# Softmax rows divided by their sums on ScalarE instead of VectorE, in a transformer layer kernel

**Profile.** One profiled execution on the slowest core, in us unless ns is written; L12 is line 12 of the kernel. 1 busy time (PEld: TensorE's weight loads), 2 busy tenths in 40 slices (PEclk: granted clock), 3 DMA queues, 4 the chain that ended last, 5 costly groups with the idle time before them and its releaser, 6 DMA issues.

```text
span 1166.3 us, 14625 instructions
## 1 busy us (share of the span) xinstructions
PE 1154.3 (99%) x5442; PEld 955.9 (82%) x5442; DVE 556.9 (48%) x900; ACT 420.2 (36%) x686; POOL 32.6 (3%) x49
## 2 busy tenths in 40 slices
PE   9999999999999999999999999999999999999997
PEld 8888888888888778888898887779888888888886
DVE  3533333343338588774785733356433333343325
ACT  4312212332225377543453544345221221233222
POOL 3000000000001011000000000000000000000000
PEclk9999999999999999999999999999999999999999
DMA  8532232232322222242153441132323223232211
GB/s 297 195 108 90 90 108 90 93 124 90 103 78 79 84 91 82 82 145 84 63 180 97 149 134 55 37 107 92 127 90 108 90 90 108 90 118 98 90 36 73
DMA packets 33563, 120.85 MB, mean 104 GB/s; under 512 B 3900, under 2 KB 3916, under 8 KB 33264
## 3 DMA queue, kind: packets, MB, share of 16 engines
q1 hardware_dynamic: 30528, 109.07, 27.7%
q0 software_dynamic: 2992, 11.19, 2.8%
HBM read 118.13 MB, written 2.11 MB: 103 GB/s over the span
## 4 chain that ended last, share of the span: by engine, by line
PE 97%; DVE 1%; ACT 0%; issue 0%; DVEq 0%; POOL 0%; POOLq 0%
PE ps L435 30%; PE ps L437 30%; PE ps L436 30%; PE ps L867 1%; PE ps L857 1%; PE ps L452 1%; PE ps L657 1%; PE ps L678 1%; PE ps L729 1%; PE ps L745 1%; PE ps L650 0%; PE ps L586 0%; PE ps L649 0%; PE ps L839 0%; DVE lg L1512 0%
## 5 line engine op out<-in xcount | busy, mean ns | idle before, releaser
L1312 DVE TENSOR_TENSOR wlo<-raw,whi 128x1024 fp32r<-128x1024 f32 x196 | 239.4, 1226 | 387.0 <-ACT whi L896 386.0
L435 PE MATMUL ps<-xth,whi 128*128 128x512 f32 (+1 forms) x924 | 357.7, 387 | 0.0
L437 PE MATMUL ps<-xth,wlo 128*128 128x512 f32 (+1 forms) x924 | 353.1, 382 | 0.0
L436 PE MATMUL ps<-xtl,whi 128*128 128x512 f32 (+1 forms) x924 | 352.9, 382 | 0.0
L896 ACT ACTIVATE whi<-raw 128x1024 fp32r<-128x1024 f32 (+1 forms) x204 | 207.0, 1037 | 153.0 <-PE ps L437 141.8
L436 PEld LDWEIGHTS ps<-xtl,whi 128*128 128x128 f32 x924 | 173.8, 188 | 33.9 <-issue 1.0
L437 PEld LDWEIGHTS ps<-xth,wlo 128*128 128x128 f32 x924 | 173.7, 188 | 33.9
L435 PEld LDWEIGHTS ps<-xth,whi 128*128 128x128 f32 x924 | 173.8, 188 | 33.7 <-issue 1.0
L435 PE MATMUL ps<-whi,hhi 128*128 128x512 f32 x480 | 189.4, 395 | 0.0
L437 PE MATMUL ps<-whi,hlo 128*128 128x512 f32 x480 | 186.9, 389 | 0.0
L436 PE MATMUL ps<-wlo,hhi 128*128 128x512 f32 x480 | 186.8, 389 | 0.0
(11 more groups left out here) (173 smaller groups left out, 950.6 us busy)
## 6 DMA issues: line engine op xcount, KB each, us to landing
raw<-in_units SPq DMA_DIRECT2D x204, 512.0 KB, 3.3
gb<-in_ln_g POOLq DMA_DIRECT2D x4, 512.0 KB, 4.1
gb<-in_ln_b POOLq DMA_DIRECT2D x4, 512.0 KB, 5.4
xn<-in_x POOLq DMA_DIRECT2D x4, 512.0 KB, 12.1
wb<-in_bias_by_key POOLq DMA_DIRECT2D x8, 256.0 KB, 3.0
out<-xn SPq DMA_DIRECT2D x8, 256.0 KB, 2.1
gsp<-g_rows POOLq DMA_DIRECT2D x1, 1024.0 KB, 4.7
memn<-in_mem_cols POOLq DMA_DIRECT2D x1, 1024.0 KB, 6.0
```

Of the source, the lines that this page charges most:

```text
L435: mm(dst, lh, rh, start=start, stop=False)
L436: mm(dst, lh, rl, start=False, stop=False)
L437: return mm(dst, ll, rh, start=False, stop=stop)
L1312: v.tensor_tensor(wlo[c % SPL][:, :], raw[c % RAW][:, :], whi[c % SPL][:, :].bitcast(F32), ALU.subtract).then_inc(lo_done, 1)
```

**Starting point.**

| what | value |
|---|---|
| median of 3 runs | 1168.4 us (1168.21 to 1168.5) |
| the profiled execution | 1168.23 us |
| its span | 1166.3 us |
| PE, DVE, ACT busy | 1154.3, 556.9, 420.2 us |
| PE's share of the chain that ended last | 97% |
| stage of the attention steps | about 408 to 505 us |

**Task.**

```python
p = jnp.exp(logits - mx)
s = jnp.sum(p, -1)
o = jnp.einsum('bhrnqk,bhrnke->bhrnqe', p, vv) / s[..., None]
lse = mx[..., 0] + jnp.log(s)
...
wts = jax.nn.softmax(jnp.stack(lses, 0), axis=0)
return jnp.sum(wts[..., None] * jnp.stack(outs, 0), 0)
```

**Patch.** The multiplication of the probabilities by the reciprocal of their row sum moves from VectorE to ScalarE, as a copy with a scale for each row. VectorE keeps the reciprocal and signals it. ScalarE's copy of step n-1 stands directly ahead of the exponential of step n; the last one stands behind a tanh of the convolution.

```diff
--- before.py
+++ after.py
@@ -280,6 +280,7 @@
         lg_done = sem("lg_done")
         p_done = sem("p_done")
         tr_done = sem("tr_done")
+        rinv_done = sem("rinv_done")
         p_scaled = sem("p_scaled")
         p_hi_done = sem("p_hi_done")
         p_lo_done = sem("p_lo_done")
@@ -1091,6 +1092,11 @@
                 fn(lg[n % 3][:, 0:w], lg[n % 3][:, 0:w], ACT.Exp, bias=nmax[:, n:n + 1], scale=-1.0,
                    accum_out=rsum[:, n:n + 1]).then_inc(p_done, 1)
 
+            def scale_p(n):
+                w = (n % NB + 1) * P
+                act.wait_ge(rinv_done, n + 1)
+                fn(lg[n % 3][:, 0:w], lg[n % 3][:, 0:w], ACT.Copy, scale=rinv[:, n:n + 1]).then_inc(p_scaled, 1)
+
             def p_hi(n):
                 h, i = divmod(n, NB)
                 act.wait_ge(tr_done, n + 1)
@@ -1125,10 +1131,13 @@
                     conv_tile(1)
                 if n % 4 == 1:
                     split(U_QK + 2 + n // 4 + AHEAD)
+                if n >= 1:
+                    scale_p(n - 1)
                 probs(n)
                 if n == 2:
                     exp_min()
             conv_tanh(0)
+            scale_p(NA - 1)
 
             def vm_block(b):
                 ready = (grp_done, 3 + b + 1) if b < 3 else (unit_used, U_VM + 4)
@@ -1513,12 +1522,9 @@
                                        scale=-1.0, scalar=MAX_F32, op0=ALU.add, op1=ALU.min,
                                        accum_out=nmax[:, n:n + 1]).then_inc(lg_done, 1)
 
-            def scale_p(n):
-                w = (n % NB + 1) * P
+            def invert_sum(n):
                 dve.wait_ge(p_done, n + 1)
-                step.link(v.reciprocal(rinv[:, n:n + 1], rsum[:, n:n + 1]))
-                v.tensor_scalar(lg[n % 3][:, 0:w], lg[n % 3][:, 0:w], rinv[:, n:n + 1], None, ALU.mult)\
-                    .then_inc(p_scaled, 1)
+                v.reciprocal(rinv[:, n:n + 1], rsum[:, n:n + 1]).then_inc(rinv_done, 1)
 
             def p_lo(n):
                 dve.wait_ge(p_hi_done, n + 1)
@@ -1558,7 +1564,7 @@
             for n in range(NA):
                 logits(n)
                 if n >= 1:
-                    scale_p(n - 1)
+                    invert_sum(n - 1)
                 if n >= 2:
                     p_lo(n - 2)
                 if n == 2:
@@ -1576,7 +1582,7 @@
                     k_lo(p, m)
                 if n == 29:
                     conv(0)
-            scale_p(NA - 1)
+            invert_sum(NA - 1)
             silu(0)
             p_lo(NA - 2)
             conv(1)
```

**Estimate beforehand.** The prediction took TensorE to bound the stage that the change touches. Its terms, +3.2 + 2.7 - 2.5 = +3.4 us, taken as 3, gave 1171.4 us, range 1168 to 1175.

**Effect.** The kernel now needs 0.57% more time.

| what | before | after |
|---|---|---|
| median | 1168.31 us (1168.17 to 1168.5) | 1175.62 us (1174.73 to 1175.96) |
| ratio to before | 1 | 1.0057, 95% interval 1.0045 to 1.0069 |
| the profiled execution, its span | 1168.23 us, 1166.3 us | 1175.96 us, 1173.4 us |
| DVE, ACT busy | 556.9, 420.2 us | 546.1, 434.7 us |
| PE's share of the chain that ended last | 97% | 96% |

By the medians the kernel became 7.3 us slower; by the ratio it is 6.7 us (5.3 to 8.1). VectorE was relieved of 10.8 us and ScalarE got 14.5 us. The first lines are waits of the kernel after in its attention stage, 404 to 512 us (waiter, releaser, total us, times, longest); the second of them answers to the earlier trace rows.

What follows compares the result with a forecast made beforehand.

Steps and rivals of the forecast that it cites:

- What could be won: Attention stage: TensorE's transposes wait 4.6 + 0.5 = 5.1 us for scaled probabilities, all that faster scaling could win.
- The split steps: Steps with a weight split ahead of ScalarE's copy: about 0.4 us of new wait, 8 times, 3.2 us.
- The key steps: Steps with part copy and key copies ahead of ScalarE's copy: 0.9 us more wait, 3 times, 2.7 us.
- The gain: Transposes' present waits: about 2.5 us, half of them, should go, as VectorE reaches its other work sooner.
- The sum: Whole kernel: +3.2 + 2.7 - 2.5 = +3.4 us, taken as 3 since late transposes let ScalarE catch up.
- Its two costs: New transpose waits for ScalarE's copy: 3.2 us behind weight splits and 2.7 us behind key copies.
- The strongest way to the other side: ScalarE's idle time absorbs copies, VectorE delivers earlier, most of 5.1 us goes: about 1165 us; chance of faster 0.1.

**Why the prediction was right in direction and too small.**

**The main cause.** The change made the kernel 7.3 us slower by the medians (6.7 by the ratio) because the next transpose now waits for a copy that stands in ScalarE's program order behind long work, a weight split or part and key copies, where VectorE could scale earlier. TensorE, which bounds the attention stage, starts its matmuls 0.42 to 0.46 us later at each of seven rows behind a weight split (3.1 us) and 1.04 us later at each of three rows behind part and key copies (3.1 us), and the stage grew by 6.2 us. With only the rows behind the split given back to VectorE, 8 of 32 and the narrowest, the kernel took 1.0017 times the time before; with four more rows given back, three of them behind the key copies, 1.0 times, although 20 copies stayed on ScalarE. The eight rows behind the split alone on ScalarE cost 1.0022. ScalarE's load was not the cause: copies of the same widths, added to the kernel before with nobody waiting for them, gave 1.0003.

The Trainium skill says, in "PSUM — Partial Sum Buffer", section "Engine vs sequencer instructions", that the queues of ScalarE and VectorE are strictly first in, first out. The trace agrees: the reciprocal was ready at 444.65, and the copy started at 445.35, 0.1 us before the record of the split ahead of it ends.

**What bounds the stage.** The prediction held TensorE for the bound and the waits of its transposes for all that counts. That was right, but the waits have to be read with care. In this stage a transpose's weight load that waits for nothing starts 0.23 us ahead of its matmul (442.20 and 442.43 us in the kernel before), and that much of a wait costs nothing. An estimate from this: 11.6 us in 14 waits, less 0.23 us each, are 8.4 us; 4.6 us in 11 waits before are 2.0 us. The difference of 6.3 us fits the 6.2 us that the stage grew by. That the bare waits rose by 7.0 us and the profiled span by 7.1 us is a coincidence: 0.9 us of the span lie ahead of the first transpose.

**What could be won.** It added the waits of the weight loads (4.6 us) and those of the transposes' matmuls (0.5 us) to 5.1 us. They are the same waits seen twice, and by the estimate above no more than about 2.0 us of them were TensorE's loss.

**The split steps.** It expected 0.4 us, 8 times, 3.2 us, and TensorE lost 0.42 to 0.46 us seven times, 3.1 us. Only the first of the eight steps had no wait. The copy ended where it was expected, 1.34 us behind the split's start, but partly by luck: it took 0.39 us in place of 0.30, and started 0.1 us before the split's record ends.

**The key steps.** It expected 0.9 us more, 3 times, 2.7 us. Measured were 1.04 us, together 3.1 us. This step was right in mechanism and nearly in size.

**The gain.** It expected half of the present waits, 2.5 us, to go, since VectorE would reach its other work sooner. This step failed, and with it the sum: 2.5 us is more than the about 2.0 us that there was to win, and nothing was won in all. TensorE gained 0.35 us at the rows of 512 columns, whose waits of 1.15 us are gone, and lost 0.4 us at other rows. Even the 0.35 us do not come from VectorE: these rows follow the late transposes, and once the rows ahead of them were scaled on VectorE again, they waited 0.61 to 0.62 us on ScalarE, more than the 0.38 to 0.39 before. VectorE with less to do waited for the logits, which TensorE makes: 27.9 us in place of 12.4.

**The sum.** 3.1 + 3.1 - 0.35 + 0.4 us make the 6.2 us of the stage, where the prediction summed to 3.4 and took 3, in the belief that a late transpose lets ScalarE catch up. Its two costs, 5.9 us, came out at 6.2; the gain that did not come is nearly all of the difference. The measured 1175.62 us lies 0.6 us above the top of its range. The strongest way to the other side, ScalarE's idle time absorbing the copies, was true of the load and false of the result.

**A better place would not have saved it.** With all copies moved ahead of splits and key copies in ScalarE's order the kernel took 1.0103 times the time before. ScalarE then waited 18.8 us for reciprocals (5.8 us with the change as it was), and VectorE for the high parts behind the copies.

Left open: whether another order of both engines at once, with the splits in other steps, would make the copy on ScalarE free. That was not tried.

**What to carry to other kernels.**

An engine with idle time is not a free engine: before moving an operation, look at each step for what stands ahead of it in the new engine's program order and when its consumer is due. Do not add up the waits of weight loads to price them: compare where the same matmul starts in both kernels, since a load that starts ahead of its matmul has that time to spare. And take no gain into a sum that is larger than what the bounding engine loses at that place. Where two in-order engines feed each other, moving an instruction ahead on one delays what the other waits for; follow the loop once around before expecting a gain.

**What the runs showed of the hardware.**

A copy on ScalarE with a scale for each row took 391, 510, 611 and 722 ns for 128, 256, 384 and 512 columns. A copy with a constant scale took 297, 419, 518 and 623 ns, 91 to 99 ns less; both went from SBUF to SBUF in fp32, on different tensors. The Trainium skill, "ScalarE: Activation LUTs", section "What ACT_TABLE_LOAD costs", states about 93 ns for each operand of one value per partition, and the measured difference agrees with it. VectorE's multiplication by such an operand took 314, 353, 420 and 487 ns for the same rows, so the move also went to the slower engine for this operation.
